# SSM chunk states in 32-column tiles over three banks, and carried products in 64-row tiles read straight from the states

**Profile.** How to read it: one execution, slowest core, us unless ns; L and a number is a source line. 1 busy time by engine, 2 the same in 40 slices (tenths; PEclk the granted TensorE clock), 3 DMA queues, 4 the chain that set the end, 5 groups by cost and what they waited for, 6 DMA issues and landing times. The chain is left out here.

```text
span 399.0 us, 8243 instructions
## 1 busy us (share of the span) xinstructions
PE 359.9 (90%) x3122; PEld 313.2 (79%) x3122; DVE 316.1 (79%) x676; ACT 197.2 (49%) x423; POOL 64.8 (16%) x58
## 2 busy tenths in 40 slices
PE   0997589998999799999999759999999999899993
PEld 0462379987979597977989758999997988779992
DVE  1648889977899958898599876889699589976863
ACT  2365255365463117787335556427633177863432
POOL 3200000020000370000499800000000000002430
PEclk9999969999999899999999959999999999999998
DMA  8999826799839966953995072391998279522303
GB/s 247 292 349 369 203 60 229 244 169 204 264 101 267 268 176 168 352 125 92 294 301 103 2 235 67 91 167 46 287 176 214 45 202 334 142 64 59 100 2 131
DMA packets 125125, 72.27 MB, mean 181 GB/s; under 512 B 63385, under 2 KB 111605, under 8 KB 124990
## 3 DMA queue, kind: packets, MB, share of 16 engines
q1 hardware_dynamic: 111118, 65.05, 61.3%
q10 hardware_dynamic: 13968, 6.69, 7.3%
HBM read 64.74 MB, written 6.59 MB: 179 GB/s over the span
## 5 line engine op out<-in xcount | busy, mean ns | idle before, releaser
L691 PE MATMUL bank<-h_hi,w_hi 128*128 128x320 f32 x448 | 138.6, 322 | 13.0 <-DVE h_lo L1906 10.7
L691 PE MATMUL bank<-h_lo,w_hi 128*128 128x320 f32 x448 | 134.4, 312 | 0.0
L691 PEld LDWEIGHTS bank<-h_hi,w_hi 128*128 128x128 f32 x448 | 85.6, 191 | 21.0 <-issue 12.4
L691 PEld LDWEIGHTS bank<-h_lo,w_hi 128*128 128x128 f32 x448 | 85.7, 191 | 0.2
L691 PE MATMUL bank<-h_hi,w_lo 128*128 128x320 f32 x448 | 81.8, 312 | 0.0
L1702 DVE TENSOR_TENSOR w_lo<-raw,w_hi 128x1024 fp32r<-128x1024 f32 x50 | 63.0, 1259 | 10.7 <-ACT w_hi L1272 10.4
L691 PEld LDWEIGHTS bank<-h_hi,w_lo 128*128 128x128 f32 x448 | 70.9, 191 | 0.0
L1272 ACT ACTIVATE w_hi<-raw 128x1024 fp32r<-128x1024 f32 x50 | 52.7, 1053 | 31.0 <-DMA raw<-in_w_in 16.9
L2304 POOL TENSOR_TENSOR ga<-xT,fing 128x320 f32<-128x320 f32 x4 | 6.5, 1632 | 141.8 <-DVE xT L2185 141.8
L1452 ACT ACTIVATE R<-R,sm 128x128 f32<-128x128 f32 (+2 forms) x40 | 17.7, 443 | 9.6 <-issue 5.7
L691 PE MATMUL bank<-R,Gm 128*128 128x96 f32 x128 | 17.4, 297 | 3.8 <-DVE R L2039 3.8
(11 more groups left out here) (321 smaller groups left out, 638.1 us busy)
## 6 DMA issues: line engine op xcount, KB each, us to landing
R<-in_w_ada SPq DMA_DIRECT2D x34, 512.0 KB, 6.6
raw<-in_w_in SPq DMA_DIRECT2D x32, 256.0 KB, 5.9
raw<-in_w_in SPq DMA_DIRECT2D x14, 512.0 KB, 6.2
raw<-in_w_out SPq DMA_DIRECT2D x32, 128.0 KB, 3.6
raw<-in_w_out SPq DMA_DIRECT2D x16, 256.0 KB, 4.0
raw<-in_w_ada SPq DMA_DIRECT2D x4, 512.0 KB, 8.2
R<-in_w_in SPq DMA_DIRECT2D x4, 512.0 KB, 11.4
raw<-in_w_glu SPq DMA_DIRECT2D x4, 512.0 KB, 4.4
```

Source lines behind the costliest of these rows:

```text
L691: return nc.tensor.matmul(out_, lhsT, rhs, start=start, stop=stop, skip_group_check=free)
```

**Timings so far.**

- Time, three runs: 406.49, 404.81, 400.01 us; median 404.81
- Span of the profiled execution: 399.0 us
- TensorE busy (matmul): 359.9 us, 90%
- TensorE weight load: 313.2 us, 79%
- VectorE busy: 316.1 us, 79%
- ScalarE busy: 197.2 us, 49%
- GpSimd busy: 64.8 us, 16%
- DMA: 72.27 MB, mean 181 GB/s

**Reference program.**

```python
h = rms_norm(x, norm_g) * (1.0 + scale) + shift
q, k, v, za, u, zs = split(h @ w_in)
ya = attend(rope(q), rope(k), v, sinks)          # window of 128
# S5 branch, per group of 16 channels, 64 complex states:
#   state_t = abar * state_(t-1) + bbar @ u_t
#   y_t     = Re(c @ state_t) + d * u_t
ys, hT_re, hT_im = s5_branch(u, h0_re, h0_im, ...)
mix = concatenate([ya * silu(za), ys * silu(zs)])
x = x + gate * (mix @ w_out)
```

**Modification.** The chunk states are computed in four tiles of 32 output rows for each pair, each with only the 40 columns of u of its own group, and packed 12 to a bank over 3 banks instead of 4 to a bank over 8; ScalarE copies each bank whole. Hst moves from HY to the place beside Ssb in R1, and Hblk, its zeros and its copies are gone. `carried` takes 64 rows of Gm (one group's states) and 32 columns at a time, straight from Hst. The y of the even and the odd groups goes to two different banks, with eight pairs to a bank, and `carried` for all pairs now stands ahead of `local`. ScalarE no longer waits for fin_ready before it copies y.

```diff
-        Hst = HY[:, :].rearrange("p (r i j) -> p r i j", r=2, i=NI)
         Ysb = HY[:, 0:G * J].rearrange("p (g j) -> p g j", g=G)
         R1 = sb("R1", [P, 4096])
-        Ssb = R1[:, 0:1280].rearrange("p (r i j) -> p r i j", r=2, i=NI)
-        Hblk = R1[:, 1280:1280 + 2560].rearrange("p (r i h j) -> p r i h j", r=2, i=NI, h=2)
-        Hpad = R1[:, 1280 + 2560:1280 + 2560 + PAD]
+        Sflat = R1[:, 0:2 * NI * J]
+        Ssb = Sflat.rearrange("p (r i j) -> p r i j", r=2, i=NI)
+        Hst = R1[:, 2 * NI * J:4 * NI * J].rearrange("p (r i j) -> p r i j", r=2, i=NI)
...
-                    job, r, q = f"S{n}", n % 2, n // 2
-                    pe.wait_ge(*work.room(l, job))
                     pe.wait_ge(*work.taken(l, f"WB{n}"))
-                    for i in range(4):
-                        g = 2 * (4 * q + i)
-                        ins = mm(work.bank(l, job)[:, i * NPAIR:(i + 1) * NPAIR], WB[:, q, r, i, :],
-                                 Upad[:, g * J:g * J + NPAIR], True, True)
-                    ins.then_inc(work.filled(l, job), 1)
+                for n in range(SBANKS):
+                    pe.wait_ge(*work.room(l, f"S{n}"))
+                    for x in range(SPER * n, min(SPER * (n + 1), 2 * NI)):
+                        r, i = x // NI, x % NI
+                        o = work.bank(l, f"S{n}")[:, x % SPER * J:(x % SPER + 1) * J]
+                        for c in range(4):
+                            rows = slice(c * 32, (c + 1) * 32)
+                            ins = mm(o[rows], WB[:, i // 4, r, i % 4, rows], U[:, 2 * i + c // 2, :], True, True, True)
+                    ins.then_inc(work.filled(l, f"S{n}"), 1)
...
-                def carried(n):
-
-                    pe.wait_ge(*work.room(l, f"y{n}"))
-                    for q in range(4):
-                        i = 4 * n + q
+                def y_of(i, h):
+
+                    return work.bank(l, f"y{i // 8 * 2 + h}")[:, i % 8 * J:(i % 8 + 1) * J]
+
+                def carried(half):
+
+                    for h in range(2):
+                        pe.wait_ge(*work.room(l, f"y{2 * half + h}"))
+                    for i in range(8 * half, 8 * half + 8):
                         for r in range(2):
-
-                            at = 1280 + (r * NI + i) * 2 * J
-                            mm(work.bank(l, f"y{n}")[:, q * NPAIR:(q + 1) * NPAIR],
-                               Gm[:, r, i, 1:T + 1].rearrange("p t c -> p (t c)"), R1[:, at:at + NPAIR],
-                               r == 0 and q == 0, False, True)
-
-                def local(n):
-
-                    for q in range(4):
-                        i = 4 * n + q
-                        o = work.bank(l, f"y{n}")[:, q * NPAIR:q * NPAIR + 2 * J]
-                        for h in range(2):
+                            for c in range(4):
+                                for h in range(2):
+                                    states = slice(h * NST, (h + 1) * NST)
+                                    mm(y_of(i, h)[c * 32:(c + 1) * 32],
+                                       Gm[states, r, i, 2 * c + 1:2 * c + 3].rearrange("p t c -> p (t c)"),
+                                       Hst[states, r, i, :], r == 0 and i % 8 == 0, False, True)
+
+                def local(half):
+
+                    for h in range(2):
+                        for i in range(8 * half, 8 * half + 8):
                             for c in range(4):
                                 rows = slice(c * 32, (c + 1) * 32)
-                                ins = mm(o[rows, h * J:(h + 1) * J], Toep[:, 2 * i + h, rows], U[:, 2 * i + h, :],
-                                         False, h == 1, True)
-                    ins.then_inc(work.filled(l, f"y{n}"), 1)
-
-                pe.wait_ge(H_ready, (l + 1) * 2)
+                                ins = mm(y_of(i, h)[rows], Toep[:, 2 * i + h, rows], U[:, 2 * i + h, :],
+                                         False, i % 8 == 7, True)
+                        ins.then_inc(work.filled(l, f"y{2 * half + h}"), 1)
+
+                pe.wait_ge(H_ready, l + 1)
                 carried(0)
                 carried(1)
                 pe.wait_ge(skew_in, (l + 1) * 2 * T * 16)
                 local(0)
-                carried(2)
                 local(1)
-                carried(3)
-                local(2)
-                local(3)
...
-                for n in range(8):
-                    job, r, q = f"S{n}", n % 2, n // 2
-                    act.wait_ge(*work.ready(l, job))
-                    for h in range(2):
-                        rows = slice(h * NST, (h + 1) * NST)
-                        src = work.bank(l, job)[rows, 0:4 * NPAIR].rearrange(
-                            "p (i x) -> p i x", i=4)[:, :, h * J:(h + 1) * J]
-                        ins = fn(Ssb[rows, r, 4 * q:4 * q + 4, :], src, ACT.Copy)
-                        if h == 1:
-                            ins.then_inc(work.emptied(l, job), 1)
-                        else:
-                            step.add(ins)
+                for n in range(SBANKS):
+                    x0, x1 = SPER * n * J, min(SPER * (n + 1), 2 * NI) * J
+                    act.wait_ge(*work.ready(l, f"S{n}"))
+                    fn(Sflat[:, x0:x1], work.bank(l, f"S{n}")[:, 0:x1 - x0], ACT.Copy)\
+                        .then_inc(work.emptied(l, f"S{n}"), 1)
...
-                act.wait_ge(fin_ready, l + 1)
-                for h in range(2):
-                    for n in (2 * h, 2 * h + 1):
+                for half in range(2):
+                    for h in range(2):
+                        n = 2 * half + h
                         act.wait_ge(*work.ready(l, f"y{n}"))
-                        src = work.bank(l, f"y{n}")[:, 0:4 * NPAIR].rearrange("p (q x) -> p q x", q=4)[:, :, 0:2 * J]
-                        fn(Ysb[:, 8 * n:8 * n + 8, :].rearrange("p (q h) j -> p q (h j)", h=2), src, ACT.Copy)\
+                        fn(Ysb[:, 16 * half + h:16 * half + 16:2, :],
+                           work.bank(l, f"y{n}")[:, 0:8 * J].rearrange("p (i j) -> p i j", i=8), ACT.Copy)\
                             .then_inc(work.emptied(l, f"y{n}"), 1)
-                    for n in (2 * h, 2 * h + 1):
+                    for n in (2 * half, 2 * half + 1):
                         act.wait_ge(*work.taken(l, f"y{n}"))
                     for t in range(0, T, 2):
-                        act.dma_start(y_turned(h, t), y_half(h, t)).then_inc(y_out[h], 16)
+                        act.dma_start(y_turned(half, t), y_half(half, t)).then_inc(y_out[half], 16)
...
-                own(tt(Hst[:, :, :, 1:JP:2], Hst[:, :, :, 1:JP:2], prod, ALU.add))
-                dve.wait_ge(hblk_zero, (l + 1) * 2)
-                for h in range(2):
-                    rows = slice(h * NST, (h + 1) * NST)
-                    cp(Hblk[rows, :, :, h, :], Hst[rows]).then_inc(H_ready, 1)
+                tt(Hst[:, :, :, 1:JP:2], Hst[:, :, :, 1:JP:2], prod, ALU.add).then_inc(H_ready, 1)
...
-            def state_zeros(l):
-
-                for n in range(4):
-                    unit = f"ss{(12 if l else 0) + n}"
-                    pool.wait_ge(used_of(1, unit), uses_at(1, unit))
-                for h in range(2):
-                    nc.gpsimd.memset(Hblk[h * NST:(h + 1) * NST, :, :, 1 - h, :], 0.0).then_inc(hblk_zero, 1)
```

More of the change, by code:

```diff
@@ L40 @@
 JP = SEQ // T
-PAD = 16
-NPAIR = 2 * J + PAD
 HD = 64
@@ L49 @@
 GC = 16
+SPER, SBANKS = 12, 3
 NST = 64
@@ L160, in work_jobs @@
             jobs.append((l + 1, "at0"))
-        jobs += [(l, f"S{n}") for n in range(8)]
+        jobs += [(l, f"S{n}") for n in range(SBANKS)]
         jobs += [(l, x) for x in (("kcT0", "kcT1", "rope3", "rope4", "vT", "K0") if l == 0 else
@@ L328, in build @@
         u_sb = sb("u_sb", [P, MT, T, J])
-        Upad = sb("U", [P, G * J + NPAIR - 2 * J])
-        U = Upad[:, 0:G * J].rearrange("p (g j) -> p g j", g=G)
+        Uall = sb("U", [P, G * J])
+        U = Uall[:, :].rearrange("p (g j) -> p g j", g=G)
         HY = sb("HY", [P, 2 * NI * J])
-        Hst = HY[:, :].rearrange("p (r i j) -> p r i j", r=2, i=NI)
         Ysb = HY[:, 0:G * J].rearrange("p (g j) -> p g j", g=G)
         R1 = sb("R1", [P, 4096])
-        Ssb = R1[:, 0:1280].rearrange("p (r i j) -> p r i j", r=2, i=NI)
-        Hblk = R1[:, 1280:1280 + 2560].rearrange("p (r i h j) -> p r i h j", r=2, i=NI, h=2)
-        Hpad = R1[:, 1280 + 2560:1280 + 2560 + PAD]
+        Sflat = R1[:, 0:2 * NI * J]
+        Ssb = Sflat.rearrange("p (r i j) -> p r i j", r=2, i=NI)
+        Hst = R1[:, 2 * NI * J:4 * NI * J].rearrange("p (r i j) -> p r i j", r=2, i=NI)
         P0 = R1[:, 0:1024].rearrange("p (v i k) -> p v i k", v=KV, i=NQ)
@@ L379, in build @@
             spare.append(Gm[:, :, :, :, :].rearrange("p r i t c -> p (r i t c)")[:, n * D:(n + 1) * D])
-        spare += [R2[:, 3 * D:4 * D], Upad[:, 0:D], u_sb[:, :, :, :].rearrange("p m t j -> p (m t j)")[:, 0:D]]
```

(34 more changed lines are left out.)

**Forecast.** TensorE was taken to bound most of the kernel; savings of 5.2 us in layer 0 and 6.5 in layer 1 made 11.7, less 1 to 2 for weight loads, about 10 of 404.8: 394.5 us, 388 to 400 in 8 of 10 cases.

**Outcome.** Run time went up by 6.9%.

The changed kernel takes 430.25 us, the median of four runs (429.44 to 432.99), against 403.98 us for the kernel before in the same comparison: a ratio of 1.069, interval 1.061 to 1.077. It is 26 us slower.

What follows compares the result with a forecast made beforehand.

Steps and rivals of the forecast that it cites:

- The cost of the carried products: Carried stage, TensorE: 512 records a layer take 5.5 us at 12.1 ns each or less, saving 3.5 us in layer 0, 2.2 in layer 1.
- The way to a slower time that was named: Carried products: 64-row tiles don't overlap, some 50 ns a record, 25 us a layer, near 430 us; slower by over 2%: 0.05.
- The clock: TensorE: longer waits lower its granted clock, a milder way to no change; within 2%: 0.33.
- The block-diagonal copy: VectorE, directly ahead of the carried products: 1.68 us goes in both layers.
- The chunk states: State products: 3.1 us a layer instead of 7.4, 4.3 saved; lost in layer 0 waiting for Gm, mostly kept in layer 1.

**Why the forecast of 394.5 us was wrong.**

The forecast was some 10 us faster; the change made the kernel 26 us slower. The main cause is the supply of instructions to TensorE: 256 carried products a layer in place of 32 make 768 records of matmul and weight load in a stage that had 320 (from the first carried to the last Toeplitz product), and TensorE stood idle for 14.0 us of that stage in layer 0 and 9.8 us in layer 1, waiting for no semaphore, in gaps that come after every 128 records. These 23.8 us are all of the growth of the stage (12.6 + 10.6 = 23.2 us). Another 7.7 us went to a lower clock in the scores behind it. The run that shows it is the one with the same 64-row products in full width, 128 records instead of 512: its carried products had no such gap, and the kernel fell to 412.6 us. Two more runs bear on it less sharply. The kernel before, with 128 single-column products a layer (256 records) that nobody reads added among its Toeplitz products, rose from 402.7 to 424.1 us, while as many added inside the dense projections gave 406.5 us against 404.2. So such gaps come without 64-row tiles too, but there they were only 5.4 us of the 21; the execution of the products took some 6 and a lower clock behind them some 11.

Point by point:

- **The cost of the carried products: the step that failed.** The forecast took 5.5 us for the 512 records of a layer, by the 12.1 ns that a Toeplitz record had cost, and nothing for their supply. From the first to the last they took 17.7 us in layer 0 and 13.0 us in layer 1. Executed inside a burst they cost about what was forecast: 1.65 us for 128 at a granted clock of 0.50, 12.9 ns each, and 1.99 us for the first 207 at full clock, 9.6 ns. But a block of 128 came only every 3.7 us when the DMA was otherwise quiet, 29 ns a record, and at 6.3 us once while weights were loaded at over 300 GB/s. The 12.1 ns was read from a group of short bursts, of 64, 64 and 128 records a layer, that stood between slow products, so that the supply could catch up in between. Over the whole stage of layer 1 the kernel before took 10.4 us for 320 records, 33 ns a record: it ran near the edge of the supply already. In the profile that was one number, 0.2 us idle by "issue" (for no semaphore that the profile shows) in the Toeplitz products of layer 0.
- **The Trainium skill on this.** "Runtime: NRT & Kernel Launch", section "Instruction fetch mechanics", says that an engine's program comes in blocks of 16 KiB, 256 instructions. The trace agrees: packets of 16 KB, and bursts of 128 matmuls with their 128 weight loads. The same section says that the fetch stays hidden, because the sequencer issues more slowly than the blocks arrive; here it doesn't, by 23.8 us, and the measurement decides.
- **The way to a slower time that was named.** It gave 430 us, by 64-row tiles that don't overlap, at 50 ns a record. The time came out so by luck, since the reason didn't: 12.9 ns in a burst even at half clock show that the 32-column tiles overlap, and the 128-row chunk states had the same gaps.
- **The clock.** It had been named as the milder way, to no change, and it took its part. Over the stage the granted clock fell to 0.63 and 0.57, and the scores right behind ran at 0.70 and 0.50, half of 2.4 GHz being 1.2 GHz; they took 7.7 us more for the same work. In layer 1 the first burst ran at 1.00, and after its first gap of 2.6 us the next ran at 0.50. It can fall without such gaps as well: with the carried products in full width, TensorE was busy for 16.1 of 16.4 us of the stage in layer 1, after a wait of 0.9 us, and the clock was 0.58 over the stage.
- **The block-diagonal copy.** 1.7 us forecast for layer 0; the carried stage there began 1.7 us sooner. Right.
- **The chunk states.** No gain was forecast in layer 0 and, with the copy, 4.3 us up to the carried stage of layer 1; 3.1 us were measured. Alone, with everything else as before, this part gave 403.5 us against 402.7, within the noise. The mechanism was right and the size too high: VectorE's idle time for the weight conversion had been 2.90 us, with another 0.26 us later in the stretch, and 1.84 us of it came up again at a later conversion. In layer 0 the 4 us that TensorE was to wait for Gm didn't come up; a gap of 3.0 us inside the chunk states and a lower clock behind it took up what they had saved.
- **A wait that was missed.** The second half of the carried products now stands ahead of the Toeplitz products, and one of its banks is that of the first attention scores, which VectorE empties only after two gates and two weight conversions. With half of the carried products left out, TensorE waited 8.0 and 4.1 us for it. In the changed kernel the longer gaps cover it. It is a cost of the new order that mending the supply would bring to light; with the carried products in full width 2.7 us of it showed.

What stays open: that the weight loads are what stretches a block from 3.7 to 6.3 us in layer 0 rests on the two standing side by side in one trace, where the packet started 3.8 us after the burst had begun instead of 1.0 to 1.4; no run took the loads away. Nor was it tried by how much the clock alone, without gaps, would have slowed the changed kernel.

**What to carry to other kernels.**

Splitting a matmul into small tiles that run side by side saves execution time, but each tile is one more matmul and weight load to be fetched: count the instructions of a stage and divide them by its length, and don't go by the columns alone. Here the limit was 128 records (256 instructions) in 3.7 us, and a price per record read from short bursts between slow products doesn't hold for a long run of them. Small tiles belong between long products, or should be fewer and wider, and idle time marked "issue" ahead of a group of tiny matmuls, be it 0.2 us, can be a sign that the stage is near that edge.

**What the runs showed of the hardware.**

- TensorE ran dry after each 128 records of matmul and weight load, whatever their shape (64x32 with 40 columns, 128x32 with 40 or with 1), and mostly went on 3.5 to 3.7 us after the last such start on a quiet DMA, after 6.3 us beside loads of over 300 GB/s. One packet of 16 KB started in between, 2.2 to 2.7 us before the next burst, and took 1.3 us on the quiet DMA of layer 1.
- After a stretch of slow products it can run further before it halts: 207 records of the changed carried products, 236 of its chunk states in layer 0, 206 of the Toeplitz products behind full-width carried ones.
- At full clock a record in a burst cost 9.6 to 10.1 ns as 64x32 (207 in 1.99 us, 135 in 1.37 us) and 10.0 to 12.5 ns as 128x32 (236 in 2.37 us, 64 in 0.80 us), both with 40 columns. At a clock of 0.50 it was 12.9 ns as 64x32 (128 in 1.65 us) and 18.4 ns as 128x32 (128 in 2.36 us). So eight tiles gave hardly any gain over four at full clock and a third at half clock; what bounds them wasn't tried.
- 64x128 tiles with 40 columns took 64 ns a record in the first half of the stage of layer 0 (4.12 us for 64, clock 0.90) and 110 ns in the second (7.05 us for 64, clock 0.50). The lower clock explains most of the difference.
